# Order of units, place of weight conversions, squares, pooled sums and softmax sums in a decoder block on eight cores

## The edit

The units are numbered from the end of the sequence, so that the first has 128 tiles per head and the last 16. Only the slabs up to the output projection are converted in the first stage; the others are converted in the first unit's attention, some of them after each head. In the first stage ScalarE's squares of chunk c+2 alternate with its evictions, and the first chunk's rows are normalized before constants and weights are waited for. The transfers of the softmax sums and reciprocals go from GpSimd's queue to SyncE's, between loads of keys and values. The halo copies come before the rotary tables, and the pooled sums of the next unit are finished between the residual adds. Cross attention computes the scores of a head ahead, with one exponential for both halves. The down projection waits only for the rows it reads. The data's layout over units is changed to match.

```diff
-            return max(0, (kt - 16 * i) // 4) * 128
+            return max(0, (kt - 16 * (M - 1 - i)) // 4) * 128
         def n_kt(i):
-            return 16 * (i + 1)
+            return 16 * (M - i)
         def kv0(i, hh):
-            return sum(8 * (k + 1) for k in range(i)) + hh * 2 * (i + 1)
+            return sum(8 * (M - k) for k in range(i)) + hh * 2 * (M - i)
+        def ssq_kt(i, hh):
+            return 30 if hh == 2 and i + 1 < M else min(n_kt(i) - 2, 24)
...
+        def sums_out(h, i, hh):
+            h.wait_ge(v_ev.sem, v_ev.v(i, hh, 2))
+            h.dma_start(out=Lscr, in_=Ls[0:128:32, :]).then_inc(st_L.sem, st_L.up(i, hh))
+            h.wait_ge(st_L.sem, st_L.v(i, hh))
+            h.dma_start(out=Lc, in_=Lscr.rearrange("r (p a) -> p r a", a=4)).then_inc(ld_L.sem, ld_L.up(i, hh))
+        def recips_out(h, i, hh):
+            h.wait_ge(v_rec.sem, v_rec.v(i, hh, "lam"))
+            h.dma_start(out=Rscr.rearrange("r (p a) -> p r a", a=4), in_=Rc).then_inc(st_R.sem, st_R.up(i, hh))
+        def recips_in(h, i, hh):
+            h.wait_ge(st_R.sem, st_R.v(i, hh))
+            if hh >= 1:
+                h.wait_ge(v_o.sem, v_o.v(i, hh - 1, 1))
+            h.dma_start(out=Rb, in_=Rscr[None, :, :].broadcast_to([128, 2, CH])).then_inc(ld_R.sem, ld_R.up(i, hh))
         def sp_prog(h):
+            load_xa(h, 0)
             for out, in_ in ((cst, consts), (thr, thr_d), (qkb, qkb_d), (gcols, gcols_d), (pscale, pscale_d),
...
                 h.dma_start(out=out, in_=in_).then_inc(ld_const.sem, ld_const.up())
-            load_xa(h, 0)
             h.dma_start(out=angp, in_=posr[0:1, :].broadcast_to([128, NPOS])).then_inc(ld_pos.sem, ld_pos.up())
...
                 slab_load(h, i, OUT)
-                for hh in range(4):
-                    for kb in range(2 * (i + 1)):
-                        if hh > 0 or kb >= NKV:
-                            kv_load(h, kv0(i, hh) + kb, hh, kb)
+                nb = 2 * (M - i)
+                for b in range(NKV, 4 * nb):
+                    hp, k = b // nb - 1, b % nb
+                    kv_load(h, kv0(i, 0) + b, b // nb, k)
+                    if hp >= 0 and k == 1:
+                        sums_out(h, i, hp)
+                        if hp != 1 or i + 1 == M:
+                            recips_out(h, i, hp)
+                        if nb == 2:
+                            recips_in(h, i, hp)
+                    if hp >= 0 and k == 2:
+                        if hp == 1 and i + 1 < M:
+                            recips_out(h, i, hp)
+                        recips_in(h, i, hp)
+                sums_out(h, i, 3)
+                recips_out(h, i, 3)
+                recips_in(h, i, 3)
                 slab_load(h, i, CQ)
...
                 front(0, t)
+            h.wait_ge(v_wkv.sem, v_wkv.total())
             for c in range(NCH):
...
+            def scores(hh):
+                if hh < 2:
+                    h.wait_ge(a_cq.sem, a_cq.v(i, 4 + 2 * hh))
+                    h.wait_ge(v_cq.sem, v_cq.v(i, 5 + 2 * hh))
+                else:
+                    h.wait_ge(a_cs.sem, a_cs.v(i, hh - 2))
+                for mt in range(2):
+                    ins = group(h, ps(3 + 2 * (hh % 2) + mt),
+                                [(KcT[:, 2 * hh + dc, mt * 128:(mt + 1) * 128], qcT[:, 2 * hh + dc, :])
+                                 for dc in range(2)])
+                ins.then_inc(p_cs.sem, p_cs.up(i, hh))
+            def outputs(hh):
+                pc = pcT[hh % 2]
+                h.wait_ge(a_cs.sem, a_cs.v(i, hh))
+                if hh >= 1:
+                    h.wait_ge(a_cl.sem, a_cl.v(i, hh - 1, 0))
+                group(h, ps(7), [(ones, pc[:, mt, :]) for mt in range(2)]).then_inc(p_cl.sem, p_cl.up(i, hh))
+                for dc in range(2):
+                    if hh >= 1:
+                        h.wait_ge(v_co.sem, v_co.v(i, hh - 1, dc))
+                    elif dc == 1 and i + 1 < M:
+                        h.wait_ge(v_rope.sem, v_rope.v("B", i + 1, 0))
+                    group(h, ps(dc), [(Vc[:, mt, (2 * hh + dc) * 128:(2 * hh + dc + 1) * 128], pc[:, mt, :])
+                                      for mt in range(2)]).then_inc(p_co.sem, p_co.up(i, hh, dc))
+            scores(0)
             for hh in range(4):
-                pc = pcT[hh % 2]
-                for mt in range(2):
-                    cross_bank_free(h, i, 5 * hh + mt)
-                    group(h, ps(GB[(5 * hh + mt) % 4]),
-                          [(KcT[:, 2 * hh + dc, mt * 128:(mt + 1) * 128], qcT[:, 2 * hh + dc, :])
-                           for dc in range(2)]).then_inc(p_cs.sem, p_cs.up(i, hh, mt))
-                cross_bank_free(h, i, 5 * hh + 2)
-                h.wait_ge(a_cs.sem, a_cs.v(i, hh, 1))
-                group(h, ps(GB[(5 * hh + 2) % 4]), [(ones, pc[:, mt, :]) for mt in range(2)]).then_inc(
-                    p_cl.sem, p_cl.up(i, hh))
-                for dc in range(2):
-                    cross_bank_free(h, i, 5 * hh + 3 + dc)
-                    group(h, ps(GB[(5 * hh + 3 + dc) % 4]),
-                          [(Vc[:, mt, (2 * hh + dc) * 128:(2 * hh + dc + 1) * 128], pc[:, mt, :])
-                           for mt in range(2)]).then_inc(p_co.sem, p_co.up(i, hh, dc))
+                if hh < 3:
+                    scores(hh + 1)
+                outputs(hh)
             h.wait_ge(v_co.sem, v_co.v(i, 3, 1))
...
                                               for kc in range(8)]).then_inc(p_up.sem, p_up.up(i, oc))
-            h.wait_ge(v_up.sem, v_up.v(i, 31))
-            if i + 1 < M:
-                h.wait_ge(v_rope.sem, v_rope.v("B", i + 1, 1))
             for sd in range(4):
                 w = slab_wait(h, i, DN + sd)
+                h.wait_ge(v_up.sem, v_up.v(i, 8 * sd + 7))
                 for n in range(8):
                     t, hf = n // 2, n % 2
+                    if sd == 0 and n == 1 and i + 1 < M:
+                        h.wait_ge(v_rope.sem, v_rope.v("B", i + 1, 1))
+                    if sd == 0 and 3 <= n < 7:
+                        h.wait_ge(v_up.sem, v_up.v(i, 25 + n))
                     for k8 in range(8):
...
-            def front(c):
-                h.wait_ge(ld_xa[c % 2].sem, ld_xa[c % 2].v(c))
-                for t in range(4):
-                    if c >= 1 or t >= 2:
-                        h.wait_ge(a_st.sem, a_st.v("A", c, t - 2) if t >= 2 else a_st.v("A", c - 1, t + 2))
-                    h.activation(out=junksA[t % 2], in_=xa[c % 2][:, t, :], func=AF.Square,
-                                 accum_out=ssn[:, t:t + 1]).then_inc(a_st.sem, a_st.up("A", c, t))
...
+            def square(c, t):
+                if t == 0:
+                    h.wait_ge(ld_xa[c % 2].sem, ld_xa[c % 2].v(c))
+                    if c == 0:
+                        h.wait_ge(v_const.sem, v_const.v("eps"))
+                if c >= 1 or t >= 2:
+                    h.wait_ge(a_st.sem, a_st.v("A", c, t - 2) if t >= 2 else a_st.v("A", c - 1, t + 2))
+                h.activation(out=junksA[t % 2], in_=xa[c % 2][:, t, :], func=AF.Square,
+                             accum_out=ssn[:, t:t + 1]).then_inc(a_st.sem, a_st.up("A", c, t))
+            def rows(c):
                 h.wait_ge(a_st.sem, a_st.v("A", c, 3))
...
-            front(0)
-            transposed(0)
-            front(1)
+            for t in range(4):
+                square(0, t)
+            rows(0)
+            for t in range(4):
+                transposed(0, t)
+            for t in range(4):
+                square(1, t)
+            rows(1)
+            angles()
             for c in range(NCH):
-                if c + 1 < NCH:
-                    transposed(c + 1)
+                for t in range(4):
+                    if c + 1 < NCH:
+                        transposed(c + 1, t)
+                    if c + 2 < NCH:
+                        square(c + 2, t)
                 if c + 2 < NCH:
-                    front(c + 2)
+                    rows(c + 2)
                 elif c + 2 == NCH:
...
                     s_, q0 = s_of(i, hh, kt), q0_of(i, kt)
-                    if hh >= 1 and kt == min(NK - 1, 28):
+                    if hh >= 1 and kt == min(NK - 1, ssq_kt(i, hh) + 2):
                         rstd_o(hh - 1)
...
                 h.activation(out=qcT[:, oc, :], in_=ps(GB[oc % 4]), func=AF.Copy).then_inc(a_cq.sem, a_cq.up(i, oc))
+            def cross_exp(hh):
+                h.wait_ge(p_cs.sem, p_cs.v(i, hh))
+                if hh >= 2:
+                    h.wait_ge(p_co.sem, p_co.v(i, hh - 2, 1))
+                b0 = 512 * (3 + 2 * (hh % 2))
+                h.activation(out=pcT[hh % 2], in_=psum[:, b0:b0 + 1024].rearrange("p (m q) -> p m q", m=2),
+                             func=AF.Exp, scale=1.0 / 16.0).then_inc(a_cs.sem, a_cs.up(i, hh))
+            cross_exp(0)
             for hh in range(4):
-                for mt in range(2):
-                    h.wait_ge(p_cs.sem, p_cs.v(i, hh, mt))
```

(151 more changed lines are left out.)

20 lines of the change are left out of this document (1 added, 19 removed).

## The computation

```python
def reference(x, mem, ...):                      # x (2, 16384, 1024) f32, mem (2, 256, 1024)
    h = rms_norm(x, g_mix)
    u, q, k, v, gate_logits = split(h @ w_in)    # 512, 512, 512, 512, 1024 columns
    y_pool = causal_multiscale_pool(u)           # means over the last 2, 4, 8, 16 rows minus u, 4 groups of 128
    q, k = apply_rope(q), apply_rope(k)          # 4 heads x 2 parts x 64
    p = softmax(mask(q @ k.T / 8))               # causal, per head and part, over 16384 keys
    o = (p[part 0] - lam * p[part 1]) @ v        # head width 128
    y_attn = rms_norm(o, g_subln) * (1 - lam_init)
    x = x + (concat(y_pool @ w_pool * pool_scale, y_attn) * sigmoid(gate_logits)) @ w_out
    x = x + cross_attention(rms_norm(x, g_cross), rms_norm(mem, g_mem))   # 4 heads of 256, 256 keys
    x = x + square(relu(rms_norm(x, g_mlp) @ w_up)) @ w_down              # 4096 wide
    return rms_norm(x, g_final)
```

## The kernel as it stood

| What | Before |
|---|---|
| median time | 5327.9 us (lowest 5324.48) |
| profiled execution, its own time | 5332.31 us |
| its span, slowest core | 5330.8 us |
| spans of the eight cores | 5301.6 to 5330.8 us |
| TensorE busy | 4522.1 us (85%) |
| ScalarE busy | 2941.4 us (55%) |
| VectorE busy | 1477.9 us (28%) |
| GpSimd busy | 450.3 us (8%) |
| 250 to 500 us: TensorE busy, granted clock, DMA share | 207.73 us, 0.91, 0.79 |
| 750 to 1000 us: the same | 109.29 us, 0.64, 0.63 |
| 4750 to 5000 us: the same | 244.94 us, 0.99, 0.22 |

### Its profile

How to read it: one execution, slowest core, us unless ns; L and a number is a source line. 1 busy time by engine, 2 the same in 40 slices (tenths; PEclk the granted TensorE clock), 3 DMA queues, 4 the chain that set the end, 5 groups by cost and what they waited for, 6 DMA issues and landing times.

```text
span 5330.8 us, 76226 instructions; the slowest of 8 cores (5301.6 to 5330.8 us)
## 1 busy us (share of the span) xinstructions
PE 4522.1 (85%) x25168; PEld 1615.4 (30%) x25168; DVE 1477.9 (28%) x3124; ACT 2941.4 (55%) x4048; POOL 450.3 (8%) x446
## 2 busy tenths in 40 slices
PE   4888872788789869997999799997999988999968
PEld 2434330232233224223322242223422223322223
DVE  3444441433332333213212231203311023100032
ACT  3555521334535732873388427893298953699941
POOL 1222220100010010001000100001000000000000
PEclk9999985798899989998999999999999999999989
DMA  5877788124224214321422133221432212322222
GB/s 148 181 173 187 189 170 141 56 99 141 68 90 153 61 70 149 97 64 64 165 80 69 59 130 123 68 72 58 149 105 64 70 62 99 112 71 68 72 76 111
DMA packets 201492, 557.42 MB, mean 105 GB/s; under 512 B 28704, under 2 KB 70560, under 8 KB 188448
## 3 DMA queue, kind: packets, MB, share of 16 engines
q1 hardware_dynamic: 165568, 468.08, 26.8%
q0 software_dynamic: 35552, 84.46, 8.6%
HBM read 531.23 MB, written 82.18 MB: 115 GB/s over the span
## 4 chain that ended last, share of the span: by engine, by line
PE 66%; DVE 8%; DMA 7%; ACT 7%; issue 6%; POOL 2%; another core or an unknown queue 1%; SPq 1%; DVEq 0%; ACTq 0%; POOLq 0%
PE psum L554 21%; PE psum L773 18%; PE psum L751 11%; PE psum L892 8%; PE psum L782 5%; DMA big<-KTs 2%; DMA big<-Rscr 2%; ACT big L936 2%; POOL big L1547 2%; ACT big L1062 1%; PE psum L568 1%; ACT big L899 1%; DMA big<-Lscr 1%; DVE big L1358 1%
## 5 line engine op out<-in xcount | busy, mean ns | idle before, releaser
L1062 ACT ACTIVATE big<-psum 128x1024 bf16<-128x1024 f32 (+3 forms) x2304 | 2040.0, 956 | 835.1 <-PE psum L751 832.6
L554 PE MATMUL psum<-big 128*128 128x512 bf16 (+2 forms) x7328 | 1701.7, 392 | 319.2 <-ACT big L961 100.2
L773 PE MATMUL psum<-big 128*128 128x512 bf16 (+3 forms) x4608 | 1349.6, 375 | 121.7 <-DVE big L1446 98.4
L554 PEld LDWEIGHTS psum<-big 128*128 128x128 bf16 x7328 | 715.8, 102 | 1226.8 <-issue 544.0
L751 PE MATMUL psum<-big 64*128 64x512 bf16 (+3 forms) x4608 | 874.6, 376 | 94.7 <-DMA big<-KTs 63.1
L1446 DVE TENSOR_TENSOR big<-big 128x256 bf16<-128x256 bf16 x512 | 150.4, 297 | 1586.8 <-ACT big L1062 1583.4
L751 PEld LDWEIGHTS psum<-big 64*128 64x128 bf16 x4608 | 226.2, 93 | 1026.3 <-issue 1021.0
L773 PEld LDWEIGHTS psum<-big 128*128 128x128 bf16 x4608 | 275.8, 98 | 633.3 <-issue 615.6
L892 PE MATMUL psum<-big 128*128 128x512 bf16 x2048 | 443.6, 379 | 15.5 <-DVE big L1481 15.3
L782 PE MATMUL psum<-big 128*32 128x512 bf16 (+3 forms) x4608 | 337.7, 370 | 0.0
L1102 ACT ACTIVATE big<-psum 128x512 bf16<-128x512 f32 x256 | 152.9, 597 | 325.4 <-PE psum L554 322.5
(11 more groups left out here) (134 smaller groups left out, 2173.4 us busy)
## 6 DMA issues: line engine op xcount, KB each, us to landing
big<-KTs SPq DMA_DIRECT2D x288, 256.0 KB, 2.8
big<-Vs SPq DMA_DIRECT2D x288, 256.0 KB, 3.1
big<-xb SPq DMA_DIRECT2D x32, 2048.0 KB, 11.4
big<-wbf_up SPq DMA_DIRECT2D x32, 2048.0 KB, 8.0
big<-wbf_dn SPq DMA_DIRECT2D x32, 2048.0 KB, 8.7
KTs<-big SPq DMA_DIRECT2D x512, 32.0 KB, 5.0
Vs<-big SPq DMA_DIRECT2D x128, 128.0 KB, 6.5
big<-wbf_g SPq DMA_DIRECT2D x8, 2048.0 KB, 8.1
```

The source lines that it names most:

```text
L554: ins = h.matmul(out, lhsT=l, rhs=r, start=(k == 0), stop=(k == n - 1))
L773: ins = h.matmul(ps(OB[cpt])[:, q0:512], lhsT=vtb[n % NKV][:, k8, :], rhs=ptb[s_ % NPT][:, cpt, q0:512], start=(kt == 0), stop=(kt == NK - 1))
L1062: h.activation(out=ptb[s_ % NPT][:, :, q0:512], in_=psum[:, 1024 * (s_ % 2):1024 * (s_ % 2) + 1024].rearrange("p (c q) -> p c q", c=2)[:, ...
```

## Measured

Faster: a run takes 6.8% less time than it did.

The changed kernel takes 0.9323 of the time before, interval [0.9294, 0.9352]. It took 4960.19, 4961.07 and 4976.87 us against 5324.48 to 5327.9 before, some 360 us less. In some executions of any of these kernels the cores of one die run at a lower clock and take longer (so the median here is 5018.4 us); all other times and ratios are of executions without it, and rows come from a die without it.

A forecast was written before the change was run, and what follows sets the result against it. TensorE was taken to bound the kernel, 4522 us busy in a span of 5331, about 809 idle. Terms of 85, 20, 90, 30, 65, 20, 35 and 25 summed to 370 us, giving 4960 us, 8 in 10 between 4880 and 5080.

The forecast's parts named there:

- The two terms for the first unit: 16-tile unit, now run last: 90 us of its waits to go, and 30 us more from a higher granted clock.
- Squares between evictions: First stage: TensorE's 100.2 us of waits for ScalarE's evictions of the values mostly go, saving 85 us.
- The opening: Kernel start: 65.7 us wait for first normalized rows, now made earlier, though weights must still arrive; 20 us saved.
- The first unit: 16 tiles per head, now run last: of 124 us of mask and key waits, 90 go.
- its clock: Slice from 750 to 1000 us: granted clock from 0.64 to near 0.93, matmul from 109 to about 75; 30 us.
- Pooled sums: Between units: cross-query copies come late as ScalarE stands behind these sums, 76.8 us in seven waits; 65 go.
- The last head's square: Between units: TensorE's wait for it, 80.4 us in eight, gets a shorter round trip, saving 35 us.
- Halo copies: Between units: TensorE's 31.5 us of waits for these copies lose 20 us.
- cross attention: Between units: 28.7 us of waits lose 25 us with scores computed a head ahead.
- The slower rival: Key loads: SyncE waits for sums, 32 heads pay, 480 us added, 5440 us; given little, slower by over 2% 0.02.

## Afterwards

### Why the prediction was right, and where it was wrong

The forecast was 4960 us, between 4880 and 5080, and the changed kernel took 4960.19 to 4976.87 us, a ratio of 0.9323 [0.9294, 0.9352]. The terms for other engines' work in the way of TensorE were of the right kind and near in size. The two terms for the first unit, 120 of the 370 us, came to almost nothing for the whole, and savings that the sum didn't hold came to about as much. That the total agrees so closely is luck.

**The main cause** is that other engines stopped keeping TensorE waiting in two places that recur: in the loop over chunks (631.7 to 537.4 us) and in the seven gaps between attentions (1753.4 to 1564.7 us). With the squares alone put back as one block, the kernel took 0.9552 of the time before instead of 0.9323, about 120 us more, and the loop 632.5 us. With the pooled sums alone put back behind the residual adds, the gaps took 66 us more and the span was 5033.4 instead of 4958.6 us. With the sums' transfers alone put back on GpSimd's queue, the ratio was 0.9436, about 60 us more.

**Squares between evictions, 85 us of waiting.** The mechanism was right, the make-up was not: the wait fell from 100.2 to 4.8 us and the loop by 94.3, but only 60 us of that was idle time. Some 31 us of new waits came in the same loop, for transposed copies that now stand behind squares of rows of x which land late (25 instead of 11 us) while a conversion runs. The rest was the clock, which the forecast didn't count here: with the squares alone put back, the loop took 96 us more, 60 of idle time and 36 of slower matmuls, at a granted clock of 0.92 with the waits and 0.96 without. Waits of 3 us, once per chunk, thus cost more than half as much again through the clock. The Trainium skill's "TensorE: Matmul & The Clock Gate" (What's actually happening) has a clock of 1.2 GHz by default and 2.4 GHz when the engine is kept busy; the rows agree, with 0.50, which is 1.2 GHz, from 840 to 850 us of the kernel before, where no matmul of scores ran, and 1.00, which is 2.4 GHz, in full stretches of attention.

**The opening, 20 us.** Right: 65.7 us of waits became 41.2 (22.6 for rows, 18.6 for weights), and the first eviction of values came 27.4 us earlier.

**The first unit, 90 us, and its clock, 30 us.** This is the step that failed: of 124 us of waits in the 16-tile unit that came first, 90 were to go by letting it come last, and its low clock was to rise to about 0.93. The 16-tile unit did lose 78.8 us, from 175.2 to 96.4, nearly all of it idle time. But the conversions now run beside the 128-tile unit, whose attention grew by 78.3 us, from 514.7 to 593.0: 49.4 us of waits for keys inside it where it had 2.8, 6.8 for values, and 22 us of slower matmuls, at a granted clock of 0.93 instead of 0.99. The wait of 30.1 us for the first keys, a part of the 124, lies ahead of whichever unit is first and is still 24.2 us. And the 30 us for the clock didn't come: the 16-tile unit runs at 0.70 as the last one where it ran at 0.62 as the first, and its matmuls take 68.2 instead of 72.1 us (before and after: window, length, then busy us of TensorE matmul, weight load, VectorE, ScalarE, GpSimd, granted clock, DMA share, GB/s):

```profile
817.00:992.00 175.00, 72.10 (x418) 22.16 (x418) 52.13 (x153) 47.57 (x70) 12.31 (x15) 0.62 0.59 111
4622.00:4718.00 96.00, 68.24 (x377) 18.77 (x378) 46.76 (x111) 45.59 (x69) 4.15 (x4) 0.70 0.23 73
```

The forecast priced what the conversions' new place frees and not what it takes. With the conversions alone put back into the first stage, that stage took 41 us more, the first unit 38 less, and the whole 0.9333: their place is worth nothing that these runs can tell. With the order of units put back as well, the whole was 0.9313: with the conversions there, the order is worth nothing either. Both kept the gains of the other edits. One of these is the sums' queue: the store of the sums that stood behind conversions on GpSimd's queue landed after 57.0 us, and after 12.1 from SyncE's, and the short unit's longest wait fell from 55.8 to 21.5 us.

**Pooled sums, 65 us.** Right in place, and in size by two errors that cancel: 76.8 us of waits are gone, and putting the sums back costs 66 us in the gaps, with 69.9 us of those waits in seven times. But the early sums lengthen TensorE's wait for normalized rows by 16 us (37.0 with the sums put back, 53.0 without), and some 14 us are slower matmuls, at a granted clock of 0.95 in the gaps against 0.97.

**The last head's square, 35 us.** Right: 80.4 became 38.9 on the slowest cores, and 67 became 32 in the mean of all eight. With the sums on GpSimd's queue it is 62.8 on the worst core, so some 24 of the 41 are the queue. The sums' copy ahead of the outputs' copies was not tried alone.

**Halo copies, 20, and cross attention, 25 us.** Close: 31.5 became 17.2, and 28.7 became 1.3. With cross attention put back the gaps took about 26 us more.

**What was left out of the sum** took the failed step's place: the clock in the loop (some 35 us) and in the gaps (26), the down projection's wait for its rows (15.3 us, now 0), and 47.7 us in the six attentions of 32 to 112 tiles. Most of the last is TensorE's wait for VectorE's copies of the next unit's transposed rows, which the change moves within a head; from 800 us on, before and after:

```profile
PE psum L644 <- DVE big L1194: 42.9, 16, 6.9
```

```profile
PE psum L677 <- DVE big L1252: 5.7, 10, 1.3
```

That place was not put back alone. TensorE's busy time in a gap, before and after (columns as above):

```profile
1402.20:1653.00 250.80, 210.75 (x989) 92.88 (x990) 78.22 (x154) 63.47 (x134) 20.27 (x19) 0.93 0.28 101
```

```profile
1279.60:1504.10 224.50, 205.41 (x987) 91.54 (x987) 78.98 (x154) 63.33 (x130) 17.73 (x15) 0.96 0.31 113
```

The same matmuls take 5 us less at 0.96 than at 0.93; over the seven gaps the difference in busy time is 26 us, 1457.1 less 1431.0, summed from such rows.

**The slower rival**, SyncE stuck with sums while keys are needed, had no weight: from 800 us on TensorE waited 49.4 us for keys, and with the sums off SyncE's queue 48.1 us.

Open: of the 189 us in the gaps, 66 are the pooled sums, 16 the queue, and about 26 cross attention, each put back alone; the other 80 or so, among them the halo copies, the sums' copy first and the down projection's wait, were not taken apart. Why the first unit's attention took 595 to 621 us in two of the runs (with the squares, and with cross attention put back), and 582 to 597 in the changed kernel's profile, isn't known either.

### What to carry to other kernels

Moving background transfers out of one stage can just move their bill, as here (41 us saved ahead of the unit, 38 paid inside it): price the stage that takes them too, at the moments when it waits for its own loads. A short wait that recurs in a steady loop can cost more than its own length, because the clock falls with it (96 us for 60 us of idle time here). And before reordering work so that a stall hits another part, ask whether the cause of the stall, here the last conversions, moves too.

### What the runs showed that was not expected

- A 128-tile unit with two buffers for keys, 515 us alone, lost 78 us to conversions beside it, although without them it keeps the DMA engines only 24% busy. In a stretch of 100 us with the engines 98% busy TensorE worked 64 us, at a granted clock of 0.81.
- The order of the units made no difference although the stalled unit changed: 657.5 and 659.5 us for the longest and the shortest unit together.
- The loop over chunks took 632 us with nine conversions inside it and with five as long as the squares stood in a block, but 572 against 537 once they didn't. The second limit, rows of x that land late beside a conversion, shows only when the first is gone: ScalarE waited 73.4 us for them with nine conversions, 41.5 with five, and not at all with the squares in a block.
